# Transposing the input unnormed and scaling at the projection's eviction, small loads by another queue, and another order of the final sums

## The chip, the cores and the metric

The kernel runs on one core of one Trainium2 chip. The metric is the device time of one execution in microseconds (us). Five engines work beside each other: TensorE (PE, matrix products and transposes), VectorE (DVE), ScalarE (ACT), GpSimd (POOL) and SyncE (SP); SP, ACT and POOL also start DMA transfers, which run on 16 shared DMA engines.

## The reference

One decoder layer over 512 tokens of width 1024, then a last RMSNorm:

```
h    = x * rsqrt(mean(x^2) + eps) * norm1_g
proj = h @ w_in                       # 1024 x 3072; columns split in q, k, v, gates
... differential attention with rotary q and k, lambda from four 64-vectors ...
... retention on the other columns ...
x    = x + concat(attention, retention) @ w_o
x    = x + MoE(RMSNorm(x))            # top 4 of 32 experts, softmax gates
out  = RMSNorm_final(x)
```

The scale `rsqrt(mean(x^2) + eps)` is one number per token (a row of x); `norm1_g` is one per column. A row's scale can therefore be applied to x, or to the row of `proj` that comes out of the product.

## The kernel before

Tokens lie in four tiles of 128 rows (`NT`), the width in eight tiles of 128 columns (`KT`). Each engine has its own instruction list, written out in program order; semaphores hold an engine until another has counted up.

**The head.** SP issues, in this order, the four tiles of x (L455), the constants (L456, one array that holds the 128x128 identity, decays and frequencies), the masks and chunk decays (L457, L458), and then the 12 chunks of `w_in` (L463, 256 columns and 1 MB each; five fit in the ring). ACT issues twelve small loads (L898: positions, `norm1_g` as columns, the four lambda vectors, gains and the router's bias, spread to 128 partitions), all counted by one semaphore, `small_loaded`. ACT then squares the four x tiles with a running sum (L907) and takes the square root (L901). DVE inverts it and multiplies x by it (L1128, into `xn`). PE transposes `xn` in 32 products with the identity (L546). ACT writes the transposed tiles times `norm1_g` in rounded form, `hT_hi` (L924), and DVE the rest, `hT_lo` (L1141); both wait for `small_loaded`. In the same way each weight chunk is split: `w_hi` by ACT (L917), `w_lo` by DVE (L1134). In ACT's list `w_hi` of chunks 0 and 1 stand ahead of `hT_hi`; in DVE's list `w_lo` of chunks 0 and 1 stand ahead of `hT_lo`.

**The projection.** PE waits for all of `hT_hi` and `hT_lo` and then makes 12 chunks of four tiles. A tile takes 24 products of 256 columns: hi*hi and lo*hi for eight k (L559, L560), then hi*lo for eight k (L564). ACT copies the even tiles out of PSUM (L937), DVE the odd ones (L1198); PE's next chunk reuses the four banks and waits for these copies. DVE's list also holds the rotary angles (L1144 to L1164), the lambda products (L1165, L1167), and a wait for ACT's exponential of them (L1174), all ahead of its first copy. ACT's sines and that exponential (L926 to L929) stand ahead of its third weight cast.

**The tail.** The experts run in passes; each pass ends with POOL scattering its 128 rows to `y_dram` (L1641, an indirect DMA that reads its row numbers from SBUF). After the last pass each token's four expert rows are loaded by rank as four parts (L526 for the first three, L529 in four pieces for the last; SP waits until the scatters that a part needs have landed). DVE adds the 16 pieces to `resid` (L1535), ACT squares (L1113) and takes roots (L901), DVE inverts and scales (L1539, L1541), SP stores (L532). In DVE's list all 16 adds stand behind the last weight split (L1525).

Of the kernel before, what the change touches and what calls it, by code (L numbers as in the profile page):

```python
# [35 lines left out]
P = 128  # L36
# [9 lines left out]
NH = 4  # L46
# [11 lines left out]
N_SMALL = 12  # L58
# [49 lines left out]
def build(nc, x, positions, norm1_g, w_in, lambda_q1, lambda_k1, lambda_q2, lambda_k2, diff_norm_g,  # L108
# [3 lines left out]
    with ctx:  # L112
# [73 lines left out]
        xn = w(4096, NT * D).rearrange("p (i c) -> p i c", i=NT)  # L186
# [89 lines left out]
        x_root = sem("x_root")  # L276
        head_root_ready = sem("head_root_ready")
# [7 lines left out]
        xn_ready = sem("xn_ready")  # L285
        xn_transposed = sem("xn_transposed")
# [93 lines left out]
        scattered = sem("scattered")  # L380
        parts_loaded = sems("parts_loaded", TOPK - 1)
# [157 lines left out]
        def _(pe):  # L539
            ident = cst[:, C_IDENT:C_IDENT + P]  # L540
            pe.wait_ge(const_loaded, 48)

            pe.wait_ge(xn_ready, NT)
            for k in range(KT):
                for i in range(NT):
                    mm = pe.transpose(bank[k][:, i * P:(i + 1) * P], xn[:, i, k * P:(k + 1) * P], ident)  # L546
                mm.then_inc(xn_transposed, 1)

            pe.wait_ge(hT_hi_made, KT)
            pe.wait_ge(hT_lo_made, KT)  # L550
            for c in range(NCHUNK):
                pe.wait_ge(w_hi_made, c + 1)
                for i in range(NT):
                    u = c * NT + i
                    if u >= 4:
                        pe.wait_ge(proj_by_act if u % 2 == 0 else proj_by_dve, (u - 4) // 2 + 1)
                    dst, at_i, s = bank[u % 4][:, 0:CW], slice(i * P, (i + 1) * P), c % PARTS
# [8 lines left out]

            for g in range(12):
# [318 lines left out]
        def _(act):  # L886
            small = [(pos_i[:, :], positions.rearrange("a (i p) -> (a p) i", p=P)),
                     (g1_col[:, :], norm1_g.rearrange("a (k p) -> (a p) k", p=P))]
            for n, row in enumerate((lambda_q1, lambda_k1, lambda_q2, lambda_k2)):
# [822 lines left out]
```

## Time and profile before

| | us |
|---|---|
| median of 3 runs (lowest, highest) | 1644.34 (1642.26, 1646.79) |
| the profiled execution | 1643.51 |
| its span, first to last instruction | 1641.7 |
| PE busy | 1525.5 (93%) |
| DVE busy | 1321.8 (81%) |
| ACT busy | 1006.8 (61%) |
| POOL busy | 336.9 (21%) |

An engine's busy share is a mean over the whole span. PE's is near its ceiling in the expert passes; at both ends of the span it is not, and there the list of waits tells which engine or transfer each of the others is held by. The granted clock of PE, 0.959 on average, is 0.5 in some stretches of the head and the tail and 1.0 in the passes.

### The profile page before, as it was taken

How to read it: one execution, taken by the hardware profiler on the slowest of the kernel's cores; microseconds unless marked ns; L12 is line 12 of the kernel's file. 1: busy time of each engine (PE TensorE's matmuls, PEld its weight loads, DVE VectorE, ACT ScalarE, POOL GpSimd, SP SyncE). 2: the span in 40 equal slices, each digit the busy share in tenths (PEclk: the TensorE clock that was granted, in tenths of full speed). 3: DMA queues.
4: the chain of work that ended last, by engine and by line, in shares of the span. 5: the costliest groups of instructions: out<-in, count | busy, mean ns of one | idle time of the engine just before them, and what ended most of it. 6: DMA issues, size and time to landing. Idle time of an engine off the chain costs nothing.

```text
span 1641.7 us, 23889 instructions
## 1 busy us (share of the span) xinstructions
PE 1525.5 (93%) x7535; PEld 1252.0 (76%) x7535; DVE 1321.8 (81%) x1260; ACT 1006.8 (61%) x897; POOL 336.9 (21%) x376
## 2 busy tenths in 40 slices
PE   3999677978999999999999999999999999999982
PEld 3999556756888888888888888888888888888861
DVE  4543562358989999999999999999899999999976
ACT  5221451125777777777777777777777777777752
POOL 0000312002122222222222222222222222222212
PEclk8999897877999999999999999999999999999986
DMA  8210701016999999999999999999999999999984
GB/s 261 91 40 1 256 1 32 26 39 208 345 365 365 343 356 364 369 370 366 368 373 351 362 353 368 377 358 368 371 369 346 357 374 361 366 367 371 367 319 165
DMA packets 141836, 476.45 MB, mean 290 GB/s; under 512 B 12784, under 2 KB 29808, under 8 KB 141744
## 3 DMA queue, kind: packets, MB, share of 16 engines
q1 hardware_dynamic: 128096, 445.23, 72.4%
q0 software_dynamic: 10128, 28.06, 4.8%
q10 hardware_dynamic: 3584, 2.78, 0.5%
q8 instruction: 18, 0.29, 0.1%
q14 instruction: 10, 0.08, 0.0%
HBM read 463.45 MB, written 21.50 MB: 295 GB/s over the span
## 4 chain that ended last, share of the span: by engine, by line
PE 89%; DVE 3%; DMA 3%; issue 2%; ACT 2%; SPq 0%; ACTq 0%; DVEq 0%; POOLq 0%
PE pair L803 23%; PE pair L811 22%; PE pair L805 22%; PE pair L693 4%; PE pair L560 3%; PE pair L559 3%; PE pair L564 3%; PE pair L818 2%; PE pair L829 2%; PE pair L778 2%; DMA ring<-in_w_in 1%; PE pair L770 1%; PE pair L740 1%; DMA expert_rows<-work,dest_cur 1%; DMA work<-h_rows,token_next 1%
## 5 line engine op out<-in xcount | busy, mean ns | idle before, releaser
L1437 DVE TENSOR_TENSOR split<-ring,split 128x2048 fp32r<-128x2048 f32 x396 | 895.8, 2289 | 63.6 <-ACT split L1038 62.9
L1038 ACT CAST split<-ring 128x2048 fp32r<-128x2048 f32 x396 | 757.3, 1913 | 240.7 <-PE pair L811 228.8
L803 PE MATMUL pair<-split,operands 128*128 128x512 f32 x1584 | 639.7, 404 | 8.3 <-issue 7.7
L805 PE MATMUL pair<-split,operands 128*128 128x512 f32 x1584 | 626.8, 396 | 0.0
L811 PE MATMUL pair<-split,operands 128*128 128x512 f32 x1584 | 435.4, 396 | 0.0
L803 PEld LDWEIGHTS pair<-split,operands 128*128 128x128 f32 x1584 | 299.0, 189 | 75.4 <-issue 8.1
L811 PEld LDWEIGHTS pair<-split,operands 128*128 128x128 f32 x1584 | 298.5, 188 | 73.2
L805 PEld LDWEIGHTS pair<-split,operands 128*128 128x128 f32 x1584 | 299.1, 189 | 66.4
L1641 POOL DMA_INDIRECT expert_rows<-work,dest_cur x33 | 76.5, 2319 | 389.3 <-PE pair L811 366.5
L1634 POOL DMA_INDIRECT work<-h_rows,token_next x34 | 76.5, 2251 | 302.1 <-DVE token_next L1432 297.3
L559 PE MATMUL pair<-split,operands 128*128 128x256 f32 x384 | 95.5, 282 | 8.7 <-issue 8.7
L560 PE MATMUL pair<-split,operands 128*128 128x256 f32 x384 | 95.6, 287 | 0.0
L1044 ACT CAST operands<-pair 128x512 fp32r<-128x512 f32 x66 | 38.8, 588 | 76.5 <-PE pair L811 43.0
L1647 POOL CAST dest_cur<-list_mid 128x1 int32<-128x1 f32 x33 | 39.9, 1209 | 209.4 <-DMA expert_rows<-work,dest_cur 209.4
L559 PEld LDWEIGHTS pair<-split,operands 128*128 128x128 f32 x384 | 73.8, 192 | 8.9 <-issue 8.9
L1615 POOL COPY first_cur<-work 128x1 f32 (+1 forms) x34 | 70.8, 2083 | 41.3 <-issue 32.7
L1198 DVE COPY work<-pair 128x256 f32<-128x256 f32 x24 | 10.2, 425 | 79.4 <-PE pair L564 79.4
L560 PEld LDWEIGHTS pair<-split,operands 128*128 128x128 f32 x384 | 73.1, 190 | 0.0
L693 PE MATMUL pair<-late_ring,work 128*128 128x256 f32 x256 | 63.2, 413 | 4.6 <-issue 2.9
L693 PEld LDWEIGHTS pair<-late_ring,work 128*128 128x128 f32 x256 | 53.3, 210 | 14.3 <-issue 3.7
L1058 ACT CAST operands<-pair 128x512 fp32r<-128x512 f32 x66 | 38.4, 581 | 36.6 <-PE pair L829 36.6
L937 ACT COPY work<-pair 128x256 f32<-128x256 f32 x24 | 8.9, 371 | 81.6 <-PE pair L564 81.6
(210 smaller groups left out, 1284.6 us busy)
## 6 DMA issues: line engine op xcount, KB each, us to landing
ring<-in_w_moe_in SPq DMA_DIRECT2D x264, 1024.0 KB, 7.6
ring<-in_w_moe_out SPq DMA_DIRECT2D x132, 1024.0 KB, 8.9
ring<-in_w_in SPq DMA_DIRECT2D x12, 1024.0 KB, 10.9
ring<-expert_rows SPq DMA_DIRECT2D x3, 2048.0 KB, 8.1
late_ring<-in_w_o SPq DMA_DIRECT2D x4, 1024.0 KB, 9.7
resid<-in_x SPq DMA_DIRECT2D x4, 512.0 KB, 6.4
h_rows<-work ACTq DMA_DIRECT2D x4, 512.0 KB, 2.7
late_ring<-expert_rows SPq DMA_DIRECT2D x4, 512.0 KB, 5.4
```

What stands on the lines that cost most here:

```text
L559: pe.matmul(dst, hT_hi[:, k, at_i], w_hi[s][:, k, :], start=(k == 0), stop=False)
L560: pe.matmul(dst, hT_lo[:, k, at_i], w_hi[s][:, k, :], start=False, stop=False)
L564: mm = pe.matmul(dst, hT_hi[:, k, at_i], w_lo[s][:, k, :], start=False, stop=(k == KT - 1))
L693: mm = pe.matmul(dst, mixT[:, i % 2, k, :], slot(s)[:, k, :], start=(k == 0), stop=(k == KT - 1))
L803: pe.matmul(dst[:, f, :], left_hi[:, k0 + k, :], hi[c.buffer][:, k, cols], start=(start and k == 0), stop=False)
L805: pe.matmul(dst[:, f, :], left_lo[:, k0 + k, :], hi[c.buffer][:, k, cols], start=False, stop=False)
L811: mm = pe.matmul(dst[:, f, :], left_hi[:, k0 + k, :], lo[c.buffer][:, k, cols], start=False, stop=(stop and k == 1))
L1038: act.copy(hi[c.buffer], raw[c.slot]).then_inc(hi_made, 1)
L1437: dve.tensor_tensor(lo[c.buffer], raw[c.slot], hi[c.buffer].bitcast(F32), ALU.subtract).then_inc(lo_made, 1)
L1615: chain(pool.tensor_copy(first_cur[:, :], col(pass_first, p)))
L1634: pool.indirect_dma_start(out=x_rows, out_offset=None, in_=h2_dram, in_offset=bass.IndirectOffsetOnAxis(ap=token_next[:, 0:1], axis=0))\
L1641: pool.indirect_dma_start(out=y_dram, in_=y_rows, in_offset=None, out_offset=bass.IndirectOffsetOnAxis(ap=dest_cur[:, 0:1], axis=0), bound ...
```

## The change

In the head, PE transposes x itself, tile by tile as it lands; `hT_hi` and `hT_lo` are made of unnormed x times `norm1_g`, and the row's scale is applied where ACT and DVE copy the projection out of PSUM. Chunk 0 runs with k outside and the four tiles inside, so that it can start on the first `hT` tiles; its hi*lo products come last. SP issues chunk 0 right behind x, and the constants (without the identity) and masks behind it. ACT issues three loads only (identity, `norm1_g`, positions, each with its own semaphore); POOL issues the ten others. ACT takes a first square root of a constant, does three squares, four `hT_hi`, `w_hi` of chunk 0, four `hT_hi`, the fourth square and the root. ACT's sines and exponential move behind its two copies of chunk 0.

In the tail, DVE's adds of parts 0 and 1 are put among and right behind the last splits; the adds of parts 2 and 3 wait for a new count, `rows_sent`, that POOL gives after it issued the last scatter. ACT takes one square root right after the last scaling of rows.

```diff
         def _(sp):
             for i in range(NT):
                 sp.dma_start(resid[:, i, :], x_rows_dram[i]).then_inc(x_loaded[i], 16)
-            sp.dma_start(cst[:, :], consts_dram).then_inc(const_loaded, 16)
-            sp.dma_start(raw_masks, masks_dram).then_inc(const_loaded, 16)
-            sp.dma_start(chunk_decay[:, :], chunk_decay_dram).then_inc(const_loaded, 16)
             for c in range(NCHUNK):
+                if c == 1:
+                    sp.dma_start(cst[:, P:C_N], consts_dram[:, P:C_N]).then_inc(const_loaded, 16)
+                    sp.dma_start(raw_masks, masks_dram).then_inc(const_loaded, 16)
+                    sp.dma_start(chunk_decay[:, :], chunk_decay_dram).then_inc(const_loaded, 16)
...
-            pe.wait_ge(const_loaded, 48)
-            pe.wait_ge(xn_ready, NT)
+            pe.wait_ge(ident_loaded, 16)
+            for i in range(NT):
+                pe.wait_ge(x_loaded[i], 16)
+                for k in range(KT):
+                    mm = pe.transpose(bank[k][:, i * P:(i + 1) * P], resid[:, i, k * P:(k + 1) * P], ident)
+                    if i == NT - 1:
+                        mm.then_inc(x_transposed_all, 1)
...
+            pe.wait_ge(w_hi_made, 1)
             for k in range(KT):
+                pe.wait_ge(hT_hi_made, max(k + 1, NT))
+                pe.wait_ge(hT_lo_made, max(k + 1, NT))
                 for i in range(NT):
-                    mm = pe.transpose(bank[k][:, i * P:(i + 1) * P], xn[:, i, k * P:(k + 1) * P], ident)
-                mm.then_inc(xn_transposed, 1)
+                    dst = bank[i][:, 0:CW]
+                    pe.matmul(dst, hT_hi[:, k, of_tile(i)], w_hi[0][:, k, :], start=(k == 0), stop=False)
+                    pe.matmul(dst, hT_lo[:, k, of_tile(i)], w_hi[0][:, k, :], start=False, stop=False)
+            pe.wait_ge(w_lo_made, 1)
+            for i in range(NT):
+                for k in range(KT):
+                    mm = pe.matmul(bank[i][:, 0:CW], hT_hi[:, k, of_tile(i)], w_lo[0][:, k, :],
+                                   start=False, stop=(k == KT - 1))
+                mm.then_inc(proj_ready, 1)
...
-                    act.copy(proj[:, i, c * CW:(c + 1) * CW], bank[u % 4][:, 0:CW]).then_inc(proj_by_act, 1)
+                    if u == 0:
+                        act.wait_ge(x_scale_ready, 1)
+                    act.activation(proj[:, i, c * CW:(c + 1) * CW], bank[u % 4][:, 0:CW], ACT.Copy, scale=stat[:, i:i + 1])\
+                        .then_inc(proj_by_act, 1)
+                if c == 0:
+                    trigonometry()
...
             scale_rows(done, 3)
+            root(48, 1, D, root_warm)
...
-            dve.wait_ge(x_root, 1)
-            chain(dve.reciprocal(stat[:, 0:NT], stat[:, 0:NT]))
-            chain.settle()
-            for i in range(NT):
-                dve.tensor_scalar(xn[:, i, :], resid[:, i, :], stat[:, i:i + 1], None, ALU.mult).then_inc(xn_ready, 1)
...
+            dve.wait_ge(small_loaded, 16 * N_SMALL)
             chain(dve.tensor_tensor(lam_rows[:, 0::2], lam_rows[:, 0::2], lam_rows[:, 1::2], ALU.mult))
...
-                    dve.tensor_copy(proj[:, i, c * CW:(c + 1) * CW], bank[u % 4][:, 0:CW]).then_inc(proj_by_dve, 1)
+                    if u == 1:
+                        dve.wait_ge(x_scale_ready, 1)
+                    dve.tensor_scalar(proj[:, i, c * CW:(c + 1) * CW], bank[u % 4][:, 0:CW], stat[:, i:i + 1], None,
+                                      ALU.mult).then_inc(proj_by_dve, 1)
...
+            add_part(0, 0)
+            add_part(0, 1)
             act_lo(done - 1, 1)
+            add_part(0, 2)
             make_lo(done, 3)
+            add_part(0, 3)
+            for i in range(NT):
+                add_part(1, i)
+            dve.wait_ge(rows_sent, 1)
+            for r in (2, 3):
+                for i in range(NT):
+                    add_part(r, i)
...
+            for dst, src in small:
+                pool.dma_start(dst, src).then_inc(small_loaded, 16)
             pool.wait_ge(qk_transposed, 12)
...
             scatter(after_last(pool) - 1)
+            pool.sem_inc(rows_sent, 1)
```

SP's list at the program's start, before the change (`in_x` is x, `in_w_in` the weight chunks, line numbers of each kernel's own file):

```order
L455 DMA resid<-in_x 128x1024 x4
L456 DMA cst<-shape_consts 128x932
L457 DMA work<-shape_masks 128x256
L458 DMA chunk_decay<-chunk_decays 128x2
L463 DMA ring<-in_w_in 128x8x256 x5
L463 DMA ring<-in_w_in 128x8x256 [waits w_lo_made,w_hi_made] x7
```

And after it:

```order
L460 DMA resid<-in_x 128x1024 x4
L469 DMA ring<-in_w_in 128x8x256
L463 DMA cst<-shape_consts 128x804
L464 DMA work<-shape_masks 128x256
L465 DMA chunk_decay<-chunk_decays 128x2
L469 DMA ring<-in_w_in 128x8x256 x4
L469 DMA ring<-in_w_in 128x8x256 [waits w_lo_made,w_hi_made] x7
```

The first weight chunk moved ahead of three loads. ACT's list at the start, behind its own loads, before the change (`operands` holds hT, `split` the weights' halves):

```order
L907 ACTIVATE work,stat<-resid 128x1024 [waits x_loaded3]
L901 ACT_TABLE_LOAD [waits eps_set]
L901 ACTIVATE stat<-stat,eps_col 128x4 [waits x_squared]
L917 CAST split<-ring 128x2048 [waits w_full0]
L917 CAST split<-ring 128x2048 [waits w_full1]
L924 ACTIVATE operands<-pair,g_col 128x512 [waits xn_transposed,small_loaded]
L924 ACTIVATE operands<-pair,g_col 128x512 [waits xn_transposed] x7
L926 ACT_TABLE_LOAD
L926 ACTIVATE cos_sin<-ring 128x128 [waits ang_ready]
L929 ACTIVATE lam<-lam 128x2 [waits lam_dots]
L917 CAST split<-ring 128x2048 [waits w_full2]
L937 COPY work<-pair 128x256 [waits proj_ready] x2
```

And after it:

```order
L926 ACTIVATE operands<-pair,g_col 128x512 [waits x_transposed_all,gain_loaded]
L926 ACTIVATE operands<-pair,g_col 128x512 [waits x_transposed_all] x3
L933 CAST split<-ring 128x2048 [waits w_full0]
L926 ACTIVATE operands<-pair,g_col 128x512 [waits x_transposed_all] x4
L922 ACTIVATE work,stat<-resid 128x1024 [waits x_loaded3]
L916 ACTIVATE stat<-stat,eps_col 128x4 [waits x_squared]
L933 CAST split<-ring 128x2048 [waits w_full1]
L933 CAST split<-ring 128x2048 [waits w_full2]
L964 ACTIVATE work<-pair,stat 128x256 [waits x_scale_ready,proj_ready]
L964 ACTIVATE work<-pair,stat 128x256 [waits proj_ready]
L937 ACT_TABLE_LOAD
L940 ACTIVATE lam<-lam 128x2 [waits lam_dots]
```

The casts of chunks 0 and 1 no longer stand ahead of hT; the exponential of lambda now stands behind two copies of chunk 0. DVE's list in the tail, before the change (`resid` is the sum, `split` and `operands` the last splits):

```order
L1437 TENSOR_TENSOR split<-ring,split 128x2048 [waits hi_made]
L1458 TENSOR_TENSOR operands<-pair,operands 128x512 [waits actT_hi_made]
L1437 TENSOR_TENSOR split<-ring,split 128x2048 [waits hi_made]
L1535 TENSOR_TENSOR resid<-resid,ring 128x1024 [waits bias_out_ready,parts_loaded0] x4
L1535 TENSOR_TENSOR resid<-resid,ring 128x1024 [waits sum_ready,parts_loaded1] x4
L1535 TENSOR_TENSOR resid<-resid,ring 128x1024 [waits sum_ready,parts_loaded2] x4
L1535 TENSOR_TENSOR resid<-resid,late_ring 128x1024 [waits sum_ready,last_part_loaded0]
```

And after it:

```order
L1469 TENSOR_TENSOR split<-ring,split 128x2048 [waits hi_made]
L1563 TENSOR_TENSOR resid<-resid,ring 128x1024 [waits bias_out_ready,parts_loaded0] x2
L1490 TENSOR_TENSOR operands<-pair,operands 128x512 [waits actT_hi_made]
L1563 TENSOR_TENSOR resid<-resid,ring 128x1024 [waits bias_out_ready,parts_loaded0]
L1469 TENSOR_TENSOR split<-ring,split 128x2048 [waits hi_made]
L1563 TENSOR_TENSOR resid<-resid,ring 128x1024 [waits bias_out_ready,parts_loaded0]
L1563 TENSOR_TENSOR resid<-resid,ring 128x1024 [waits sum_ready,parts_loaded1] x4
L1563 TENSOR_TENSOR resid<-resid,ring 128x1024 [waits sum_ready,parts_loaded2,rows_sent]
L1563 TENSOR_TENSOR resid<-resid,ring 128x1024 [waits sum_ready,parts_loaded2] x3
L1563 TENSOR_TENSOR resid<-resid,late_ring 128x1024 [waits sum_ready,last_part_loaded0]
```

Three of the twelve adds of whole parts moved ahead of the last split, and the four of part 2 wait for one thing more.

## Rows read from the trace of the kernel before

**Rows 1.** Chain that ended last, head: start us, us, what.

```profile
5.07 19.45 DMA ring<-in_w_in
...
26.34 4.73 ACT operands L924 x8
31.07 3.06 issue
...
46.54 0.96 PE pair L564 x8
```

**Rows 2.** Timeline, ACT, head: start, us, engine, line, operation [idle before <-releaser].

```profile
20.40 1.90 ACT L917 CAST split<-ring 128x2048 fp32r<-128x2048 f32 x1 [4.08 <-DMA ring<-in_w_in]
...
31.08 1.28 ACT L926 ACT_TABLE_LOAD   x1
```

**Rows 3.** Windows: stretch, length, PE, PEld, DVE, ACT, POOL busy, PEclk, DMA share, GB/s.

```profile
34.00:38.00 4.00, 3.87 (x19) 3.90 (x20) 3.66 (x19) 0.78 (x3) 0.00 (x0) 0.52 0.75 256
38.00:47.22 9.22, 9.22 (x80) 9.22 (x79) 3.17 (x6) 3.65 (x5) 0.00 (x0) 1.00 0.18 50
```

**Rows 4.** Groups by line, 9 to 60 us: busy us, mean ns | idle before.

```profile
L917 ACT CAST split<-ring 128x2048 fp32r<-128x2048 f32 x5 | 9.5, 1903 | 11.4 <-DMA ring<-in_w_in 6.3 <-PE pair L564 5.1
L1134 DVE TENSOR_TENSOR split<-ring,split 128x2048 fp32r<-128x2048 f32 x4 | 9.1, 2287 | 4.9 <-ACT split L917 4.9
...
L1141 DVE SCALAR_TENSOR_TENSOR operands<-pair,g_col,operands 128x512 fp32r<-128x512 f32 x8 | 5.4, 744 | 0.0
```

**Rows 5.** Timeline, DVE, the lambda wait and the first copy of the projection.

```profile
39.26 0.16 DVE L1174 TENSOR_TENSOR lam<-lam 128x1 f32<-128x1 f32 x1 [1.02 <-ACT lam L929]
...
41.84 0.42 DVE L1198 COPY work<-pair 128x256 f32<-128x256 f32 x1 [2.23 <-PE pair L564]
```

**Rows 6.** Windows of the head by 5 us, columns as in rows 3.

```profile
10.00:15.00 5.00, 0.00 (x0) 0.00 (x0) 0.00 (x0) 4.97 (x10) 0.00 (x0) 1.00 0.80 220
15.00:20.00 5.00, 0.55 (x3) 0.58 (x4) 2.92 (x5) 1.31 (x2) 0.00 (x0) 1.00 0.70 226
20.00:25.00 5.00, 5.00 (x29) 5.00 (x28) 2.29 (x1) 2.37 (x2) 0.00 (x0) 1.00 1.04 352
```

**Rows 7.** Line L455, the four x tiles, issued from 0.8 to 2.2: time to landing.

```profile
DMA to landing us min/median/max: 3.7/6.4/8.0
```

**Rows 8.** Line L898, ACT's twelve small loads, issued from 0.8 to 8.7: time to landing.

```profile
DMA to landing us min/median/max: 4.8/10.2/14.2
```

**Rows 9.** Line L898, its loads of positions and norm1_g, issued at 0.8 and 1.3.

```profile
DMA to landing us min/median/max: 4.8/7.4/10.0
```

**Rows 10.** Timeline, POOL: a load from its queue, and the first gather.

```profile
258.68 0.99 POOL L1571 DMA_DIRECT2D work<-in_norm_g  x1 [0.32 <-POOL work L1567]
...
376.09 1.07 POOL L1634 DMA_INDIRECT work<-h_rows,token_next  x1 [4.84 <-issue]
```

**Rows 11.** Timeline, POOL: the last scatter but one, and the last.

```profile
1579.36 2.14 POOL L1641 DMA_INDIRECT expert_rows<-work,dest_cur  x1 [11.41 <-PE pair L811]
...
1612.42 8.73 POOL L1641 DMA_INDIRECT expert_rows<-work,dest_cur  x1 [22.86 <-ACT work L1064]
```

**Rows 12.** Timeline, DVE, tail.

```profile
1573.92 6.69 DVE L1437 TENSOR_TENSOR split<-ring,split 128x2048 fp32r<-128x2048 f32 x3
...
1602.55 0.69 DVE L1458 TENSOR_TENSOR operands<-pair,operands 128x512 fp32r<-128x512 f32 x1 [3.84 <-ACT operands L1058]
...
1606.57 13.71 DVE L1535 TENSOR_TENSOR resid<-resid,ring 128x1024 f32<-128x1024 f32 x12
...
1630.62 2.45 DVE L1535 TENSOR_TENSOR resid<-resid,late_ring 128x1024 f32<-128x1024 f32 x2 [0.60 <-DMA late_ring<-expert_rows]
```

**Rows 13.** Chain that ended last, tail: the last scatter, issue to landing.

```profile
1612.42 10.95 DMA expert_rows<-work,dest_cur
```

**Rows 14.** Line L526, the third part, issued at 1606.8: time to landing.

```profile
DMA to landing us min/median/max: 8.0/8.0/8.0
```

**Rows 15.** Line L1641, the scatter issued at 1579.4: time to landing.

```profile
DMA to landing us min/median/max: 9.4/9.4/9.4
```

More of the change, by code:

```diff
@@ L57 @@
 OUT_CHUNKS = D // CW
-N_SMALL = 12
+N_SMALL = 10
 KH = KT // 2
@@ L902, in root, with square_of_x, hT_high @@
                                scale=1.0 / mean_of).then_inc(ready, 1)
-            for i in range(NT):
+            def square_of_x(i):
                 act.wait_ge(x_loaded[i], 16)
                 act.activation(junk1[:, i, :], resid[:, i, :], ACT.Square, accum_out=stat[:, i:i + 1]).then_inc(x_squared, 1)
-            act.wait_ge(x_squared, NT)
-            act.wait_ge(eps_set, 1)
-            root(0, NT, D, x_root)
+            def hT_high(k):
+                act.wait_ge(x_transposed_all, k + 1)
+                act.activation(hT_hi[:, k, :], bank[k], ACT.Copy, scale=g1_col[:, k:k + 1]).then_inc(hT_hi_made, 1)
             def w_in_hi(c):
@@ L917, in w_in_hi, with trigonometry @@
                 act.copy(w_hi[c % PARTS], ring[:, c % W_RAW]).then_inc(w_hi_made, 1)
-            w_in_hi(0)
-            w_in_hi(1)
-            act.wait_ge(small_loaded, 16 * N_SMALL)
-            for k in range(KT):
-                act.wait_ge(xn_transposed, k + 1)
-                act.activation(hT_hi[:, k, :], bank[k], ACT.Copy, scale=g1_col[:, k:k + 1]).then_inc(hT_hi_made, 1)
-            act.wait_ge(ang_ready, 2)
-            act.activation(cos_sin[:, 0], ang[:, 5], ACT.Sin).then_inc(trig_ready, 1)
-            act.activation(cos_sin[:, 1], ang[:, 3], ACT.Sin).then_inc(trig_ready, 1)
-            act.wait_ge(lam_dots, 1)
-            act.activation(lam[:, 2:4], lam[:, 0:2], ACT.Exp).then_inc(lam_exp, 1)
+            def trigonometry():
+                act.wait_ge(ang_ready, 2)
+                act.activation(cos_sin[:, 0], ang[:, 5], ACT.Sin).then_inc(trig_ready, 1)
+                act.activation(cos_sin[:, 1], ang[:, 3], ACT.Sin).then_inc(trig_ready, 1)
+                act.wait_ge(lam_dots, 1)
+                act.activation(lam[:, 2:4], lam[:, 0:2], ACT.Exp).then_inc(lam_exp, 1)
+            act.wait_ge(eps_set, 1)
+            act.activation(stat[:, 55:56], eps_col[:, 0:1], ACT.Sqrt).then_inc(root_table, 1)
+            for i in range(NT - 1):
+                square_of_x(i)
+            act.wait_ge(gain_loaded, 16)
+            for k in range(KT // 2):
+                hT_high(k)
+            w_in_hi(0)
+            for k in range(KT // 2, KT):
+                hT_high(k)
+            square_of_x(NT - 1)
+            act.wait_ge(x_squared, NT)
+            root(0, NT, D, x_root)
+            w_in_hi(1)
             for c in range(NCHUNK):
@@ L1523, in _, with add_part @@
             make_lo(done, 2)
+            def add_part(r, i):
+                dve.wait_ge(parts_loaded[r] if r < TOPK - 1 else last_part_loaded[i], 16)
+                if r:
+                    dve.wait_ge(sum_ready, (r - 1) * NT + i + 1)
+                else:
+                    dve.wait_ge(bias_out_ready, 2 * NT)
+                dve.tensor_tensor(resid[:, i, :], resid[:, i, :], parts[r][:, i, :], ALU.add).then_inc(sum_ready, 1)
+            add_part(0, 0)
+            add_part(0, 1)
             act_lo(done - 1, 1)
+            add_part(0, 2)
             make_lo(done, 3)
[L1526 to L1535 removed]
+            add_part(0, 3)
[5 more added lines that the diff above has]
+                    add_part(r, i)
+            chain = Chain(dve, tail_step)
             dve.wait_ge(gf_loaded, 16)
@@ L1546, in _ @@
         def _(pool):
+            small = [(b_router_row[:, :], for_all_partitions(b_router[0]))]
+            for n, row in enumerate((lambda_q1, lambda_k1, lambda_q2, lambda_k2)):
+                small.append((lam_rows[:, n, :], for_all_partitions(row[0])))
+            for h in range(NH):
+                small.append((gain_row[:, h * P:(h + 1) * P], for_all_partitions(diff_norm_g[0])))
+            small.append((gain_row[:, 512:D], for_all_partitions(ret_norm_g.rearrange("a h c -> (a h c)"))))
+            assert len(small) == N_SMALL
+            for dst, src in small:
+                pool.dma_start(dst, src).then_inc(small_loaded, 16)
             pool.wait_ge(qk_transposed, 12)
```

55 lines of the change are left out of this document (23 added, 32 removed).

## The prediction

> **What bounds the kernel now.** I read the page first: PE is busy 93% of the span, and in the expert passes nothing of the change runs. So I looked for the two stretches in which PE waits, with the chain of waits and then the timelines of the engines around it.
>
> In the head the chain goes from a weight load that lands at 5.07 + 19.45 = 24.5 over the eight hT_hi of ACT (26.34 to 31.07) and a further 3.06 us to PE's first product at 34.13 [rows 1]. The reader is to see that this is an order of lists: chunk 0 had been ready for its cast at 20.40 [rows 2], but the cast of chunk 1 stands ahead of hT_hi, and PE waits for all of hT_lo. PE then runs its first products at a granted clock of 0.52, after its idle stretch, and the rest at 1.00 [rows 3]; chunk 0 ends at 46.54 + 0.96 = 47.5, that is 13.4 us for its 96 products [rows 1]. From there on chunks follow each other without a gap of PE, so what chunk 0 gains the whole program gains.
>
> In the tail the chain goes through the last scatter: issued at 1612.42, landed 10.95 later, at 1623.37 [rows 13]. The last part's loads, their adds, the norm and the store follow it and take the 18.3 us to the end of the span. Of the 10.95 us POOL itself took 8.73; the scatter before took it 2.14 [rows 11]. DVE meanwhile ran twelve adds back to back, 1606.57 to 1620.28 [rows 12], and POOL finished 0.87 us after the last of them.
>
> **The sum in the head.** All of it is counted against the profiled execution, 1643.5 us.
>
> Removed from the path to PE's first product: the four multiplications by the scale, the wait of 32 transposes for them, and the casts and splits of chunk 1 ahead of hT. The squares, the root and the inversion stay, but are needed only at the first copy of chunk 0, over 10 us later; the product's time hides them.
>
> What is late next is chunk 0 itself. Its landing is the unknown. The last x tile is issued at 2.2 and lands 8.0 later, at 10.2 [rows 7]. Chunk 0 follows it directly now; 1.05 MB take 3.0 us at the 352 GB/s of 20 to 25 us, or 4.7 us at the 220 to 226 of 10 to 20 us, when the small loads were in flight [rows 6]: 13.2 to 14.9. The other end is no gain at all, 20.3, since the small loads still compete, from POOL's queue and during x. Against that, 0.47 MB of constants and 0.13 MB of masks no longer lie ahead of it, 1.7 to 2.7 us. Between these, and nearer to the rate that the small loads left, I take 16.5.
>
> Before that, PE has transposed x (32 transposes took 5.97 us; most now run while later tiles load), and norm1_g, which landed 10.0 after its issue at 1.3, at 11.3 [rows 9], lets ACT make four hT_hi at 4.73 / 8 = 0.59 each by about 14. So from 16.5: cast of chunk 0, 1.90, to 18.4 [rows 4], PE starts at 18.5. The other four hT_hi end at 20.8, DVE's last hT_lo (5.4 / 8 = 0.67) at 21.5, and w_lo of chunk 0 (2.29) at 23.8 [rows 4]. PE does not wait for these: its 32 products on the first four k take it to about 23.9 at the low clock, and it wants w_lo after 64. With the same 13.4 us, cold start included, chunk 0 ends at 31.9.
>
> The change adds one wait here. DVE's first copy stands behind the lambda chain, and ACT's part of that chain now stands behind its copies of tiles 0 and 2. Tile 2 is ready at 30.9; copy 0.4, two table loads at 1.28 [rows 2], and two sines and an exponential, small instructions of 0.2 to 0.3 each, 0.8, make 34.7; then DVE's two small steps (0.4) and the copy of tile 1, 0.42 [rows 5]: 35.6. PE's first tile of chunk 1 needs no such copy and ends at 34.7 (24 products at 9.22 / 80 = 0.115 [rows 3]); its second waits 0.9 us. Behind the waiting DVE stand w_lo of chunk 2 and the copy of tile 3, both in time for PE by several us. POOL's ten loads must have landed before the lambda products: at up to 0.99 us each to issue [rows 10] the last goes out by 11, and with the longest landing of before, 14.2 [rows 8], it is there at 25, when DVE is still at the splits of chunks 0 and 1.
>
> Gain in the head: 47.5 - 31.9 - 0.9 = 14.7 us. If chunk 0 lands at 13.2, ACT must still cast chunk 2 before its first copy, so it is at most about 17.5; if it lands at 20.3, 3.8 less than I take, 11.
>
> The scale at the copies is free: a copy of 0.42 becomes a multiplication of the same shape, in copies that wait for PE [rows 5].
>
> **The sum in the tail.** Eight of the adds (mean 13.71 / 12 = 1.14) now come before the scatter. Two go into DVE's 3.84 us of idle before its split at 1602.55, one before the last split, which waited for ACT until then, and five more from 1606.57 end at 1612.3 [rows 12]. So DVE is silent when the scatter starts at 1612.42, and the four adds of part 2 could not start before part 2 lands anyway, at 1606.8 + 8.0 = 1614.8 [rows 14]; the new wait on POOL costs nothing as long as POOL is done by then. With those adds done at 1619.4 they end before the last part's first piece arrives.
>
> POOL's own time: 1.07 in the gather that met no DVE instruction with two SBUF inputs [rows 10], which would end it at 1613.5. From POOL's end to landing the trace has 10.95 - 8.73 = 2.2 with idle DMA engines [rows 11, 13], and 9.4 - 2.14 = 7.3 beside weight loads [rows 15, 11]. The third part is still landing until 1614.8, so I add 0.7 to the near row: landed at 1616.4, a gain of 7.0. The ends are 7.7 (no sharing) and 1.5 (9.4 after issue, as beside weight loads).
>
> The Trainium skill ("SBUF — State Buffer", "Who interferes with whom") speaks both for and against: a DVE instruction with two SBUF inputs contends with a GpSimd instruction that reads SBUF, but tensor_tensor did not stall DMA there, because making descriptors needs only the write side (the page calls this inferred). By the second half the tail would gain nothing. The trace agrees with the first: this scatter reads its row numbers, and the scatter at 1579.36 ended at 1581.50, 0.89 after the split it met had ended at 1580.61 [rows 11, 12], the same 0.87 as above.
>
> The early square root takes a table load (1.28) off ACT's tail, but DVE takes its first inverse only after the last add, when ACT is ahead: nothing gained.
>
> **Sum.** 14.7 + 7.0 = 21.7; 1643.5 - 21.7 = 1621.8. The median of the three runs is 0.8 above the profiled one and their spread 4.5, so I say 1622.
>
> **Rivals.** First, the tail gives nothing or little (1.5), because the scatter's 8.73 us is its own: it is the last and is issued after a long silence of POOL. For it: the earlier scatters met one split each, never eight adds in a row. Against it: POOL ended right behind DVE both times. 1643.5 - 14.7 = 1628.8, or 1627.3 with the 1.5. The second half of the page's rule above leads here.
>
> Second, chunk 0 lands no earlier. For it: 10 to 20 us moved only 220 GB/s while the small loads were in flight [rows 6], and these are as many as before. 1643.5 - 11 - 7 = 1625.5. The Trainium skill ("DMA: Bandwidth & Descriptors", "Issuing engines are not separate DMA queues") would have it so: issuing from another engine saves only issue time, the transfers interleave on the same 16 engines. That the constants' bytes go behind speaks for a gain all the same.
>
> Third, slower. POOL's ten loads land late and hold DVE at the lambda products; behind it stand the copies of tiles 1 and 3, which PE's second tile of chunk 1 waits for. That tile began at about 50.3 before; with the tail's 7 us the change loses from 57.3 on, which needs the small loads at 54.5, when before the last was in by 22.9 (8.7 + 14.2). At 60 it would be 1649. POOL has nothing else to do then, and DVE no two-input work on SBUF until its splits: very unlikely.
>
> **How the numbers follow.** Forecast 0.62, first rival 0.16, second 0.16, third 0.03; 0.03 for both of the first two together, 1643.5 - 11 = 1632.5. About 0.3%, 4.9 us, is what can be told from no change; all cases but the third are below it. The forecast's own range is 1617 to 1626: 17.5 + 7.7 at best, 11 + 7 at worst. The two next cases end at 1629, so the range is 1616 to 1629. Faster 0.95, same 0.02, slower 0.03.
>
> **What would show it.** In the profile after: chunk 0's cast near 16.5 and PE's first 256-column product right behind it; chunk 0's end near 32; a gap of about 1 us before PE's second tile of chunk 1; the last scatter at 1 to 1.5 us of POOL and landed some 4 us after its issue; the adds of part 2 released by the part's load, not by POOL. I am wrong if PE's first product waits for hT_lo or norm1_g rather than the cast, if ACT stands at chunk 2's load while tile 0 is ready, or if POOL's last scatter still takes 8 us beside a silent DVE.

## The result, and the profile after

The kernel after takes 1633.42 us (median of 7 runs, 1626.27 to 1639.35), the kernel before 1644.79 on the same chip (7 runs, 1641.36 to 1646.79): a ratio of 0.9929, 95% interval 0.9905 to 0.9953. It is 0.7% faster, about half of the gain that was forecast, and its runs lie 13 us apart where those of before lie 5. Its profiled execution was the slowest of the seven, 1639.35 (span 1637.2), so that the two traces differ by 4.5 us only: of 16.7 us gained, 9.0 in the head and 7.7 in the tail, some 12 were given back in between. The milestones of the two traces show where:

| us from the start of the span | before | after | difference so far |
|---|---|---|---|
| chunk 0's cast starts | 20.40 | 21.79 | +1.4 |
| PE's first product of the projection | 34.13 | 23.74 | -10.4 |
| end of the projection | 174.22 | 165.24 | -9.0 |
| end of attention (last value product) | 234.84 | 225.67 | -9.2 |
| end of retention (last output product) | 255.37 | 255.49 | +0.1 |
| last scatter but one | 1579.36 | 1579.83 | +0.5 |
| last scaling of rows (ACT) | 1610.41 | 1614.00 | +3.6 |
| last scatter landed | 1623.37 | 1619.25 | -4.1 |
| end | 1641.7 | 1637.2 | -4.5 |

**The head.** The chain of the kernel after, head (start us, us, what), answers to [rows 1]:

```profile
2.77 19.00 DMA ring<-in_w_in
21.79 1.91 ACT split L933
23.74 0.58 PE pair L564
...
33.46 2.89 PE pair L569 x24
```

The eight hT_hi and the wait behind them are gone, and PE starts right behind the cast. But chunk 0 lands 1.4 us later than before, not 4 earlier. ACT's timeline shows what else is late, the last x tile and norm1_g (answers to [rows 2]):

```profile
10.90 1.06 ACT L922 ACTIVATE work<-resid 128x1024 f32<-128x1024 f32 x1 [3.90 <-DMA resid<-in_x]
...
19.06 2.42 ACT L926 ACTIVATE operands<-pair,g_col 128x512 fp32r<-128x512 f32 x4 [7.01 <-DMA g_col<-in_norm_g]
21.79 1.90 ACT L933 CAST split<-ring 128x2048 fp32r<-128x2048 f32 x1 [0.31 <-DMA ring<-in_w_in]
```

The x tiles (line L460, answers to [rows 7]) took up to 12.5 us from issue to landing where they took 8.0:

```profile
DMA to landing us min/median/max: 3.7/6.9/12.5
```

and norm1_g (line L911, issued at 1.2; the slower of the two in [rows 9]) took 17.9 instead of 10.0, so that it held ACT's first four hT_hi, and with them the cast behind them, to 21.48; chunk 0 held the cast only 0.31 us longer:

```profile
DMA to landing us min/median/max: 17.9/17.9/17.9
```

From PE's first product on, things went as written: windows of the kernel after (columns as in [rows 3]) show the low clock and then the high one, and chunk 0 takes 37.30 - 23.74 = 13.56 us.

```profile
23.74:27.80 4.06, 4.06 (x19) 4.06 (x20) 3.49 (x5) 4.03 (x8) 0.00 (x0) 0.50 1.10 348
27.80:37.30 9.50, 9.50 (x81) 9.50 (x81) 7.57 (x22) 4.67 (x5) 0.00 (x0) 1.00 1.08 346
```

PE's timeline has the new wait for DVE's first copy before its second tile of chunk 1:

```profile
41.14 0.39 PE L580 MATMUL pair<-split,operands 128*128 128x256 f32 x1 [0.97 <-DVE work L1229]
```

**Retention.** Windows over this stage, from its first output product to its last, of the kernel before:

```profile
238.13:255.37 17.24, 15.02 (x96) 10.82 (x96) 3.63 (x9) 4.85 (x27) 3.80 (x3) 0.93 0.00 1
```

and of the kernel after:

```profile
228.97:255.49 26.52, 24.31 (x96) 17.46 (x96) 3.63 (x9) 4.86 (x27) 3.81 (x3) 0.50 0.00 1
```

The same 96 matmuls; DVE, ACT and POOL are busy as long as before. Only PEclk differs: 0.50 against 0.93, and PE needs 24.31 instead of 15.02 us. The clock fell from 2.4 to 1.2 GHz at 229.2, shortly behind the longest wait of PE in this part, between the last attention product and the first retention scores (PE's timeline of the kernel after):

```profile
227.47 1.16 PE L657 MATMUL pair<-work 64*128 64x128 f32 x16 [1.80 <-ACT work L1012]
```

The kernel before has the same 1.80 us there, and its clock fell at 252.9, near the stage's end.

**The tail.** In the chain of the kernel after, PE's first product behind the loop over the passes waits for nothing that the profile shows:

```profile
1592.76 6.95 issue
1599.71 0.79 PE pair L825
...
1616.01 3.24 DMA expert_rows<-work,dest_cur
```

In the chain of the kernel before that piece was 3.1 us shorter:

```profile
1592.29 3.86 issue
```

The scatter, last line, answers to [rows 13]: 3.24 from issue to landing instead of 10.95. POOL's and DVE's timelines of the kernel after (answer to [rows 11, 12]):

```profile
1616.01 1.00 POOL L1692 DMA_INDIRECT expert_rows<-work,dest_cur  x1 [26.40 <-ACT work L1094]
```

```profile
1610.15 5.76 DVE L1563 TENSOR_TENSOR resid<-resid,ring 128x1024 f32<-128x1024 f32 x5
1618.71 4.63 DVE L1563 TENSOR_TENSOR resid<-resid,ring 128x1024 f32<-128x1024 f32 x4 [2.80 <-issue]
1623.26 2.56 DVE L1563 TENSOR_TENSOR resid<-resid,late_ring 128x1024 f32<-128x1024 f32 x2
```

DVE is silent from 1615.9, 0.1 us before the scatter's start, to 1618.71, when the third part has landed (issued at 1610.34), 1.7 us behind POOL's end: the wait for POOL costs nothing.

### The profile page after: what moved, and what is told of

It is laid out like the page before. It is cut to its first block, busy times and chain, and to the rows that moved or that the text cites. A ratio compares the mean times of both kernels' runs of the same rounds, so it can differ in the third digit from the quotient of the medians.

```text
span 1637.2 us, 23897 instructions
## 1 busy us (share of the span) xinstructions
PE 1536.7 (94%) x7535; PEld 1259.5 (77%) x7535; DVE 1319.8 (81%) x1256; ACT 1008.9 (62%) x898; POOL 328.5 (20%) x386
## 4 chain that ended last, share of the span: by engine, by line
PE 90%; DVE 3%; DMA 2%; issue 2%; ACT 2%; ACTq 0%; SPq 0%; DVEq 0%; POOLq 0%
PE pair L825 23%; PE pair L833 22%; PE pair L827 22%; PE pair L715 4%; PE pair L581 3%; PE pair L585 3%; PE pair L580 2%; PE pair L840 2%; PE pair L851 2%; PE pair L800 2%; DMA ring<-in_w_in 1%; PE pair L792 1%; PE pair L762 1%; PE pair L675 1%; DVE row_max L1243 1%
## 5 line engine op out<-in xcount | busy, mean ns | idle before, releaser
L825 PE MATMUL pair<-split,operands 128*128 128x512 f32 x1584 | 639.2, 404 | 11.5 <-issue 10.8
L825 PEld LDWEIGHTS pair<-split,operands 128*128 128x128 f32 x1584 | 299.0, 189 | 78.6 <-issue 11.2
L833 PEld LDWEIGHTS pair<-split,operands 128*128 128x128 f32 x1584 | 298.5, 188 | 72.8
L827 PEld LDWEIGHTS pair<-split,operands 128*128 128x128 f32 x1584 | 299.2, 189 | 66.8
L1692 POOL DMA_INDIRECT expert_rows<-work,dest_cur x33 | 68.8, 2084 | 393.1 <-PE pair L833 366.7
L580 PE MATMUL pair<-split,operands 128*128 128x256 f32 x352 | 86.3, 280 | 1.0 <-DVE work L1229 1.0
L581 PE MATMUL pair<-split,operands 128*128 128x256 f32 x352 | 86.5, 285 | 0.0
L1698 POOL CAST dest_cur<-list_mid 128x1 int32<-128x1 f32 x33 | 35.1, 1063 | 215.0 <-DMA expert_rows<-work,dest_cur 215.0
L580 PEld LDWEIGHTS pair<-split,operands 128*128 128x128 f32 x352 | 66.7, 189 | 1.2 <-DVE work L1229 1.2
L1229 DVE TENSOR_SCALAR work<-pair,stat 128x256 f32<-128x256 f32 x24 | 11.6, 483 | 68.4 <-PE pair L585 68.3
L581 PEld LDWEIGHTS pair<-split,operands 128*128 128x128 f32 x352 | 66.0, 187 | 0.0
L964 ACT ACTIVATE work<-pair,stat 128x256 f32<-128x256 f32 x24 | 11.4, 474 | 80.2 <-PE pair L585 75.6
```

What stands on the lines that cost most here:

```text
L580: pe.matmul(dst, hT_hi[:, k, at_i], w_hi[s][:, k, :], start=(k == 0), stop=False)
L581: pe.matmul(dst, hT_lo[:, k, at_i], w_hi[s][:, k, :], start=False, stop=False)
L825: pe.matmul(dst[:, f, :], left_hi[:, k0 + k, :], hi[c.buffer][:, k, cols], start=(start and k == 0), stop=False)
L827: pe.matmul(dst[:, f, :], left_lo[:, k0 + k, :], hi[c.buffer][:, k, cols], start=False, stop=False)
L833: mm = pe.matmul(dst[:, f, :], left_hi[:, k0 + k, :], lo[c.buffer][:, k, cols], start=False, stop=(stop and k == 1))
L1692: pool.indirect_dma_start(out=y_dram, in_=y_rows, in_offset=None, out_offset=bass.IndirectOffsetOnAxis(ap=dest_cur[:, 0:1], axis=0), bound ...
```

## The experiments

Times are medians; the kernel before stood at 1646.18 us beside the first four and at 1644.16 beside the rest, so that times of the two groups compare to some 2 us only. Retention is taken from its first output product to its last. The wait after the loop is all of PE's idle time there, of which the chain shows the last piece (10.8 in the kernel after, 7.7 in that before).

| run | us | ratio, 95% interval | retention us, PEclk | wait after the loop | last scatter |
|---|---|---|---|---|---|
| head_only | 1639.28 | 0.9955 (0.9941 to 0.9968) | 26.2, 0.51 | 10.6 | 8.72 |
| tail_only | 1636.91 | 0.9944 (0.9928 to 0.9959) | 17.2, 0.93 | 7.6 | 1.00 |
| late_small | 1624.78 | 0.9887 (0.9869 to 0.9905) | 17.5, 0.91 | 10.8 | 1.00 |
| fill | 1623.43 | 0.9870 (0.9856 to 0.9884) | 17.7, 0.89 | 7.7 | 1.00 |
| before_fill | 1641.25 | 0.9987 (0.9975 to 0.9999) | 17.4, 0.92 | 7.7 | 8.71 |
| late_fill | 1615.88 | 0.9838 (0.9818 to 0.9857) | 17.7, 0.90 | 7.7 | 1.00 |
| pad | 1632.66, one run | - | 26.3, 0.51 | 7.7 | 1.00 |
| after_again | 1631.97, one run | - | 21.7, 0.68 | 10.8 | 1.00 |
| act_small | 1621.38, one run | - | 17.8, 0.89 | 10.8 | 1.00 |
| beside | 1635.42, one run | - | 21.7, 0.68 | 10.8 | 1.91 |
| beside_free | 1635.66, one run | - | 16.5, 0.98 | 10.6 | 12.13 |

**One part of the change at a time.** head_only takes the tail's edits out of the kernel after and puts the sixteen adds back behind the last split:

```diff
-            add_part(0, 0)
-            add_part(0, 1)
...
-            dve.wait_ge(rows_sent, 1)
...
-            pool.sem_inc(rows_sent, 1)
...
-            root(48, 1, D, root_warm)
```

> The head of the kernel after with the tail of the kernel before (the sums in their old place, no wait for the last scatter, no early square root). Theory 1 (what the head gains, the retention stage gives back in part, since TensorE's granted clock falls earlier in it, at a place that differs from run to run): projection ends about 9 us earlier than before (165 instead of 174), and the total gains less than that and varies: median 3 to 6 us under the kernel before, runs more than 6 us apart. Rival (the gain of the head arrives whole and the tail is worth only the rest of 11 us): 9 us under before, runs within 5 us.

Its projection ended at 166.38, 7.8 us earlier than before, and its runs went from 1635.17 to 1645.24, 10 us apart; the median gained 6.9, a little more than I expected. In its profiled execution (1645.24, the slowest of the six) retention took all of it back (PEclk 0.51) and the wait behind the loop another 3 us. tail_only is the kernel before with the tail's edits:

```diff
+            add_part(0, 0)
+            add_part(0, 1)
             act_lo(done - 1, 1)
...
+            dve.wait_ge(rows_sent, 1)
```

> The head of the kernel before with the tail of the kernel after. Theory 1 (the last scatter is short because VectorE no longer has adds queued back to back beside it): the last scatter takes about 1.0 us on POOL instead of 8.73, and the time is 6 to 8 us under the kernel before, with runs as close together as before's. Rival (the 3.1 us that TensorE's first product of the last down stage came later in the kernel after belongs to the new tail's code): the scatter is short, but that product again comes 3 us later, and the gain is 4 us.

POOL's timeline of tail_only:

```profile
1612.58 1.00 POOL L1654 DMA_INDIRECT expert_rows<-work,dest_cur  x1 [23.16 <-ACT work L1066]
```

The scatter starts where it did before (1612.42) and is 7.7 us shorter; the profiled span is 7.6 us under that of before, the median 9.3. The wait behind the loop stayed at 7.6: the rival is wrong, and the 3 us come with the head's code.

**The small loads.** late_small:

```diff
+            pool.wait_ge(w_full[0], 16)
             for dst, src in small:
                 pool.dma_start(dst, src).then_inc(small_loaded, 16)
```

> The kernel after, with POOL's ten small loads held back until chunk 0 of w_in has landed. Theory 1 (their short packets take turns with those of x, norm1_g and chunk 0): x's last tile is there by 10.5 us instead of 14.7, norm1_g by 11 to 13 instead of 19.1, chunk 0 by 14 to 17 instead of 21.8, and projection ends 4 to 7 us earlier than in the kernel after. Rival (the 4-byte loads of norm1_g and positions on ACT's queue are what slows them): chunk 0 and norm1_g land within 1.5 us of the times in the kernel after, and the projection ends as there.

x took at most 7.2 us, norm1_g 10.5, and chunk 0 (line L469, issued at 2.9) 10.0 instead of 19.0:

```profile
DMA to landing us min/median/max: 10.0/10.0/10.0
```

That is 12.9, earlier than expected; its cast, at 13.99, now waits only for ACT's own first hT_hi. The projection ended at 157.88, 7.4 us earlier than in the kernel after, a little more than expected too. The ten loads had slowed all three; nothing else was changed. act_small has ACT issue them behind its own three, at the program's start:

```diff
+            for dst, src in small:
+                act.dma_start(dst, src).then_inc(small_loaded, 16)
...
-            for dst, src in small:
-                pool.dma_start(dst, src).then_inc(small_loaded, 16)
```

> The kernel after with the ten small loads issued by ACT, behind its three, as the kernel before had them, instead of by POOL. Theory 1 (they slow x and norm1_g because POOL's queue moves them at the same time; on ACT's queue they stand behind norm1_g and wait): x's last tile by 11 us and norm1_g by 10 to 13 us, as when the loads are held back, chunk 0 between 14 and 20 us. Rival (the chip's DMA engines share the work by packets whatever queue it came from): x, norm1_g and chunk 0 within 1.5 us of 14.7, 19.1 and 21.8, as in the kernel after.

x took at most 7.0, norm1_g 10.2 and chunk 0 10.1 (line L469, issued at 2.9):

```profile
DMA to landing us min/median/max: 10.1/10.1/10.1
```

Earlier than theory 1 had it; but ACT now pays. Its queue held the first of the ten for 3.85 us, and it issued the last at 10.91, so that it did its first square at 12.95 instead of 4.49 and the cast at 18.34 (ACT's timeline of act_small):

```profile
12.95 1.04 ACT L931 ACTIVATE work<-resid 128x1024 f32<-128x1024 f32 x1
...
18.34 1.90 ACT L942 CAST split<-ring 128x2048 fp32r<-128x2048 f32 x1
```

Nine of the loads went out between 6.2 and 11.5 here, against 2.0 to 6.9 from POOL; act_small does not tell apart whether their place in ACT's queue or this delay helped. The kernel before does in part: there ACT issued the same ten from 1.8 to 9.1, about as early as POOL, and x took at most 8.0 us and norm1_g 10.0. So an early issue alone does not slow them. But on ACT's queue the ten stood behind norm1_g, and the first of them, issued at 1.8, landed at about 11.7; from POOL's queue the first landed at 6.8. The queues in the first 25 us (packets, MB, share of the time of the 16 engines), first ACT's of the kernel before with all its twelve loads, then POOL's of the kernel after with the ten:

```profile
q10 hardware_dynamic: 3008, 0.68, 12.7%
```

```profile
q0 software_dynamic: 368, 0.67, 27.7%
```

The packets of the same bytes took more than twice the time from POOL's queue. How much of the delay is due to this, and how much to the loads' running beside x and norm1_g instead of behind them, no run tells apart. The Trainium skill (DMA: Bandwidth & Descriptors, "Issuing engines are not separate DMA queues") says that another issuing engine saves issue time only, since all transfers interleave on the same engines. That they interleave fits these runs. That only issue time changes does not: chunk 0 took 19.0 us beside POOL's loads and 10.1 beside ACT's.

**The clock in retention.** fill puts matmuls that nobody reads into PE's waits, in banks that are free there:

```diff
+            def filler(b, n):
+                for _ in range(n):
+                    pe.matmul(bank[b][:, 384:512], ident_bf[:, :], causal_bf[:, :], start=True, stop=True)
             def ret_score(i):
                 if i >= 2:
+                    filler(2 * (i % 2) + 1, 8)
                     pe.wait_ge(state_ready, 2 * (i - 1))
+            filler(7, 24)
             pe.wait_ge(exp_done, 2 * NU)
```

> The kernel after, with 24 unused bf16 matmuls of 128 columns put into TensorE's wait of 1.8 us between the last attention product and the first retention scores, and 8 into each later wait for the retention state (their results are overwritten unread). Theory 1 (TensorE's clock is cut to 0.5 in the retention stage after that wait): the granted clock stays 1.0 through the stage, which takes about 17 us from the first retention product instead of 26.5, the median is 1624 to 1628 and the runs are within 6 us of each other. Rival (the stage is held by the other engines, or the clock is cut for another reason): the stage takes 24 us or more, and the median stays within 3 us of the kernel after's 1633.

PE's timeline of fill has 0.46 us left of the 1.80:

```profile
227.16 1.16 PE L662 MATMUL pair<-work 64*128 64x128 f32 x16 [0.46 <-ACT work L1018]
```

Its windows, the stage up to where the clock fell, and behind it:

```profile
228.70:242.70 14.00, 12.89 (x102) 9.59 (x102) 3.59 (x9) 4.86 (x27) 3.51 (x3) 1.00 0.00 0
242.70:246.40 3.70, 3.70 (x11) 2.49 (x10) 0.00 (x0) 0.00 (x0) 0.30 (x1) 0.50 0.00 0
```

17.7 us, a median of 1623.43, and four runs within 2.6 us of each other: the theory's numbers. More work on PE made the program 10 us faster. Not all of that is the clock: 3.1 us are the shorter wait behind the loop (table), which pad gets further down without any work, so that about 7 us are left for the clock (an estimate from two medians and two traces). before_fill is the control, the same edit in the kernel before:

```diff
+                    filler(2 * (i % 2) + 1, 8)
...
+            filler(7, 24)
```

> The kernel before with the same unused matmuls in the waits around its retention stage as in the run with fillers in the kernel after (24, 8 and 8 of them). Theory 1 (the fillers only give back a clock that the kernel after had lost in this stage; the kernel before had it in its profiled run): the stage stays at 17 us, the median is at most 4 us under before (1641 to 1645), and the difference between the two kernels with fillers is the sum of what head and tail gain in their own stages, 16 to 18 us. Rival (the fillers speed the stage up in any kernel): 8 us or more under before.

2.9 us. With fillers in both, the kernels differ by 1641.25 - 1623.43 = 17.8, which is 10.3 at the end of the projection (175.81 and 165.51 in their traces) and 7.7 in the scatter. after_again is the kernel after, unchanged:

> The kernel after once more, unchanged. Theory 1 (the place in the retention stage where the granted clock falls differs from run to run, and the time with it): if the run is near 1626 the stage takes 17 to 19 us and the clock falls late in it or behind it, if near 1639 about 26 us; each us that the stage takes longer is found in the time of the run. Rival (the runs differ elsewhere, in the passes): the stage takes 26 us whatever the time is.

It was neither of the two times I had named but between them, 1631.97, and so was the stage, 21.7 us; its windows up to and behind the clock's fall at 238.7:

```profile
231.00:238.70 7.70, 6.40 (x52) 4.83 (x54) 2.26 (x6) 3.17 (x18) 1.27 (x1) 1.00 0.01 2
238.70:252.70 14.00, 13.05 (x48) 9.02 (x46) 1.30 (x3) 1.69 (x11) 2.53 (x2) 0.50 0.00 0
```

52 matmuls take 7.70 us at the upper level, 48 take 14.00 at the lower. The two spans of one and the same kernel (1637.2 and 1630.1) are 7.1 us apart. after_again is 2.0 later at the end of attention (227.63 against 225.67), takes 4.8 less in this stage and 3.5 less from there to the first product of the passes (at 377.79 against 384.16), where its half-clock stretches are also shorter; the rest of the way gives 0.8. So these two runs of the kernel after differ mainly by where the clock falls; the other six were not traced.

**Both together.** late_fill, on the kernel after:

```diff
+                    filler(2 * (i % 2) + 1, 8)
...
+            filler(7, 24)
...
+            pool.wait_ge(w_full[0], 16)
```

> Both of the edits that helped, in the kernel after: POOL's ten small loads held back until chunk 0 has landed, and the unused matmuls in the retention waits. Theory 1 (two separate costs, chunk 0's landing and the clock in the retention stage): projection ends at 158 us, retention takes 17 us in every run, median 1614 to 1618, runs within 6 us of each other. Rival (one of the two takes back what the other gives, as the clock did with the head's gain): 1621 or more.

1615.88, runs from 1614.88 to 1619.64, projection end at 157.15: theory 1. This version beats both kernels: 1.6% under before, 17.5 us under after.

**The wait behind the loop.** pad adds waits that are met long before, and no work, ahead of PE's first transposes and of those of the mixed heads:

```diff
+            for _ in range(80):
+                pe.wait_ge(eps_set, 1)
             pe.wait_ge(ident_loaded, 16)
...
+            for _ in range(80):
+                pe.wait_ge(ident_loaded, 16)
             def mix_product(i):
```

> The kernel after with 160 waits on semaphores that were raised long before, in two places where TensorE has nothing to do (80 ahead of its first transposes, 80 in its wait after the retention stage): 80 more instructions in its program, none of them work; the fillers' 40 matmuls, each with its weight load, are as many. Theory 1 (TensorE's wait after the loop over the passes, 7.67 us before and 10.75 after with nothing in the profile to wait for, hangs on where the code after the loop lies in TensorE's program): it is 7.7 us again, as in the run with fillers. Rival (it hangs on the clock or on the fillers' work): 10.5 to 10.8 us, as in the kernel after.

The chain of pad:

```profile
1589.36 3.88 issue
```

3.88 again, with retention still at PEclk 0.51, and in beside_free the wait is long (10.6) with retention at 0.98: so it is neither the clock nor the fillers' work. What pad changes is the length of PE's program, and with it where the code behind the loop lies. The table's wait is 7.6 to 7.7 us in all kernels with before's program for PE, or with 80 instructions added to either program, and 10.6 to 10.8 in all with that of after. The Trainium skill (Runtime: NRT & Kernel Launch, "Instruction fetch mechanics") says that a taken branch to code outside what is held must fetch it first. A displacement of the code could act in this way; but the traces of before and after show no packet of a code queue between 1580 and 1600, so that it is not shown how the wait comes about.

**What holds the scatter.** beside puts six unused adds in the place of DVE's wait for POOL, each waiting for the one before:

```diff
-            dve.wait_ge(rows_sent, 1)
+            for i in range(6):
+                chain(dve.tensor_tensor(w(8192, D), parts[0][:, i % NT, :], parts[1][:, i % NT, :], ALU.add))
+                chain.settle()
```

> The kernel after with VectorE's wait for the last scatter replaced by six unused adds of 128x1024, one behind the other, so that VectorE runs adds while POOL issues the last scatter. Theory 1 (adds queued back to back on VectorE hold POOL's issue of the scatter, as in the kernel before): the scatter takes 6 to 9 us on POOL instead of 1.00. Rival (the scatter was long for another reason, such as the transfer of the parts that landed then): 1.0 to 2.2 us.

A miss: the scatter, at 1608.45, took 1.91 us. DVE's timeline of beside:

```profile
1608.27 7.52 DVE L1575 TENSOR_TENSOR work<-ring 128x1024 f32<-128x1024 f32 x6
```

Six adds take 7.52 here, 1.25 each; twelve in the kernel before took 13.71, 1.14 each. In the kernel before each add starts before the one ahead of it has ended; here each waits for that end, and the scatter ended about 0.86 us behind the first of these pauses. beside_free lets the six write to six places, with no wait between them:

> As the run with six unused adds beside the last scatter, in which the scatter took 1.91 us, but the six write to six places and none waits for the one before it, as the adds of the kernel before. Theory 1 (it is a queue of adds with no pause between them that holds POOL's issue: there each add waited for the one before, and the scatter ended 0.86 us after the first pause; in the kernel before it ended 0.87 us after the last add): the scatter takes 7 us or more, and ends 0.8 to 0.9 us after VectorE's first pause. Rival (the pauses do not matter, the adds of the kernel before delayed the scatter in another way): 2 to 3 us.

DVE's timeline, then POOL's, of beside_free:

```profile
1601.38 6.90 DVE L1574 TENSOR_TENSOR work<-ring 128x1024 f32<-128x1024 f32 x6
1608.19 4.63 DVE L1563 TENSOR_TENSOR resid<-resid,ring 128x1024 f32<-128x1024 f32 x4
1619.94 2.56 DVE L1563 TENSOR_TENSOR resid<-resid,late_ring 128x1024 f32<-128x1024 f32 x2 [7.12 <-DMA late_ring<-expert_rows]
```

```profile
1601.55 12.13 POOL L1693 DMA_INDIRECT expert_rows<-work,dest_cur  x1 [25.77 <-ACT work L1094]
```

The ten adds follow each other without a pause to 1612.82; the scatter ends at 1613.68, 0.86 behind them. All these adds read two SBUF tiles; whether DVE work that reads one would hold the scatter too was not tried.

## Why the prediction was wrong

- **Order in the head: right.** PE's first product stands right behind chunk 0's cast; 13.56 us for chunk 0 (13.4 foretold), 0.97 of waiting before chunk 1's second tile (0.9).
- **Chunk 0's landing, 16.5: the first step that failed, and with it norm1_g's, 11.3.** Chunk 0 landed at 21.8, outside even the end that I had called no gain (20.3). norm1_g landed at 19.1, and four hT_hi stand between it and the cast: had chunk 0 been there at 16.5, the cast would still have started at 21.5. I took x and norm1_g over from the rows of before and let the small loads slow chunk 0 alone, by the rate that they had left it from ACT's queue. But from POOL's queue they run ahead of where they ran before, beside x and norm1_g, and their packets take more than twice the time. A landing read with the competitors behind is no upper bound once they stand beside it. Worth 14.7 - 9.0 = 5.7 us; late_small, where chunk 0 lands at 12.9, gives 7.4 back. The second rival had the place right, and with its 11 us still too much gain.
- **"What chunk 0 gains the whole program gains": failed.** I had read PE's clock in the head and not in the stages between. Retention lasted 9.3 us longer in the profiled execution, by the granted clock: fill takes the loss away, and before_fill, which had no such loss, gains 2.9 us only. That the new head brings this loss about is not shown: without fillers the clock fell right behind the wait and stayed down in three of the eight traces with the new head (after, head_only, pad) and in neither of the two with the old one.
- **A term that I did not have:** 3.1 us of waiting behind the loop, which come with the new head's code in PE's program and go with 80 more instructions that do nothing (pad).
- **The tail, 7.0: right.** 7.7 (10.95 - 3.24), by the mechanism that was written: POOL 1.00 us beside a silent DVE (1.07 taken), adds of part 2 released by the part's load. The first rival is out: beside a silent DVE the same scatter takes 1.00, and beside ten adds 12.13. Of the Trainium skill's rule (SBUF — State Buffer, "Who interferes with whom") the first half fits, as this scatter reads its row numbers from SBUF and the adds have two inputs there; the half by which tensor_tensor leaves the making of descriptors alone did not save this scatter, since these are tensor_tensor adds. Whether they held the making of its descriptors or its reading of row numbers, the runs do not show.
- **The slower case** did not come near: DVE reached the lambda products at 34.56 without a wait for the small loads.
- **Not tried apart:** the early square root, and the scale at the copies.

In the profiled execution: 21.7 - 5.7 - 9.3 - 3.1 + 0.7 = 4.3; measured 4.5. This execution was the slowest of the seven, and the clock's share is smaller in the others: over the medians, 1644.79 - 1633.42 = 11.4 us apart, the same terms leave 21.7 - 5.7 - 3.1 + 0.7 - 11.4 = 2.2 us for the clock, an estimate that sets medians beside single traces. There the landings in the head are the largest term. That fill comes out at 1623.43, near the forecast, is in part chance: its head gains 8.7 where I had 14.7, and from the end of retention to the last scatter but one it takes 3.6 us less than before, by the clock, which I had not counted on.

## What to carry to other kernels

A gain ahead of a stage that PE bounds can be lost again to the clock: look at the granted clock of each later stage in windows, in more than one execution, and fill PE's waits with unread matmuls before judging. Small loads that nobody needs soon go out behind the first loads that everybody waits for; which engine's queue carries them can decide whether they run beside those or behind. An indirect DMA of POOL that others wait for should not be issued into a row of DVE adds of two SBUF tiles without a pause: order that work ahead of it, or let it pause once.

## What the runs showed that was not expected

- At half clock PE was busy for 24.31 of 26.52 us and the clock did not rise: it stayed at 0.50 from 229.2 to 270.1. And behind the same wait of 1.80 us it fell at once in after, head_only and pad (229.2 to 230.6), and only 8 us or more later in before, late_small and after_again; in act_small it fell at once (224.6) and rose again at 228.0. What decides it is open.
- From POOL's queue, ten loads of 0.66 MB in all (64 KB four times, 256, 32 four times and 16 KB) delayed a 4 KB load by 7.4 us (17.9 against 10.5 from issue to landing) and 1 MB of weights by 9.0 (19.0 against 10.0).
- 80 instructions that do nothing took 3.1 us off a wait more than 1.3 ms later.
